# Which two down chunks of a 128-slot expert block are multiplied unsplit: the first and third in place of the second and fourth

### What is the reference?

```python
D_MODEL = 1024; N_EXPERTS = 32; TOP_K = 4; D_EXPERT = 1024

def _moe(h, w_router, b_router, w_e1, b_e1, w_e2, b_e2):
    logits = xf @ w_router + b_router
    top_val, top_idx = lax.top_k(logits, TOP_K)
    top_w = jax.nn.softmax(top_val, axis=-1)
    ...
    def expert_block(args):
        xb, e = args
        gu = xb @ w_e1[e] + b_e1[e]
        gate = jnp.minimum(gu[:, :D_EXPERT], SWIGLU_LIMIT)
        up = jnp.clip(gu[:, D_EXPERT:], -SWIGLU_LIMIT, SWIGLU_LIMIT)
        act = (up + 1) * (gate * jax.nn.sigmoid(SWIGLU_ALPHA * gate))
        return act @ w_e2[e] + b_e2[e]
    ...
```

### What does the change do?

In A blocks down chunks 8 and 10 are now multiplied raw, and 9 and 11 are split. The halves of the activations change places with them (`a32` gets the first and `a_a` the second two of each four), and ScalarE and VectorE make the copy and the subtraction for 9 and 11 at the places where they made those for 8 and 10. Blocks of 64 slots are as before.

```diff
--- before.py
+++ after.py
@@ -151,7 +151,7 @@
         return n if self.var is None else self.var * (m * self.stride) + n
 
 
-NATIVE_UP, NATIVE_DOWN = (3, 7), (9, 11)
+NATIVE_UP, NATIVE_DOWN = (3, 7), (8, 10)
 FIRST_SPLIT = (4, 5, 6, 7)
 
 
@@ -1127,8 +1127,8 @@
                 if kind == "B":
                     s.activation(a_b[:, :, 0:CAP_B], turned[:, :, 0:CAP_B], ACT.Copy).then_inc(aT_hi, 1)
                 else:
-                    s.activation(a32[:, :, :, :], turned_g[:, :, 2:4, :], ACT.Copy)
-                    s.activation(a_a[:, :, :, 0:P], turned_g[:, :, 0:2, :], ACT.Copy).then_inc(aT_hi, 1)
+                    s.activation(a32[:, :, :, :], turned_g[:, :, 0:2, :], ACT.Copy)
+                    s.activation(a_a[:, :, :, 0:P], turned_g[:, :, 2:4, :], ACT.Copy).then_inc(aT_hi, 1)
 
             def sigmoid(u, cap):
 
@@ -1152,12 +1152,13 @@
             def turn_a_up(u, x_late=False, next_x="B", y=True):
 
                 hi_w(u, 0, 1, 2, 4, 5, 6)
+                rest = [i for i in u.chunks if i >= M1]
                 hi_a(u.b, u.down)
-                hi_w(u, 8)
+                hi_w(u, rest[0])
+                rest = rest[1:]
                 if y:
                     act.wait_ge(chunk_used, u.b(MS, UP0))
                     y_copy(u.b, 2, CAP_A)
-                rest = [i for i in u.chunks if i > 8]
                 if not x_late:
                     hi_w(u, rest[0])
                     hi_x(u.b, next_x)
@@ -1183,9 +1184,9 @@
                 else:
                     act.wait_ge(chunk_used, u.b(MS, UP0))
                     y_copy(u.b, 2, CAP_A)
-                hi_w(u, 8)
+                hi_w(u, 9)
                 hi_x(u.b, "A")
-                hi_w(u, 10)
+                hi_w(u, 11)
                 act.wait_ge(chunk_used, u.used(M1 - 1))
                 up_low()
                 act.wait_ge(low_used, nb(1, 0))
@@ -1741,7 +1742,7 @@
                 if kind == "B":
                     v.tensor_tensor(a_b[:, :, CAP_B:P], turned[:, :, 0:CAP_B], a_b[:, :, 0:CAP_B].bitcast(F32), ALU.subtract).then_inc(aT_done, 1)
                 else:
-                    v.tensor_tensor(a_a[:, :, :, P:2 * P], turned_g[:, :, 0:2, :], a_a[:, :, :, 0:P].bitcast(F32), ALU.subtract).then_inc(aT_done, 1)
+                    v.tensor_tensor(a_a[:, :, :, P:2 * P], turned_g[:, :, 2:4, :], a_a[:, :, :, 0:P].bitcast(F32), ALU.subtract).then_inc(aT_done, 1)
 
             def select(b, kind):
 
@@ -1767,9 +1768,10 @@
                 lo_w(u, 0)
                 glu_out(u.b, u.down)
                 lo_w(u, 1, 2, 4, 5, 6)
+                rest = [i for i in u.chunks if i >= M1]
                 lo_a(u.b, u.down)
-                lo_w(u, 8)
-                rest = [i for i in u.chunks if i > 8]
+                lo_w(u, rest[0])
+                rest = rest[1:]
                 if not x_late:
                     lo_w(u, rest[0])
                     lo_x(u.b, next_x)
@@ -1787,10 +1789,10 @@
                 glu_out(u.b, u.down)
                 lo_w(u, 2, 3, 4, 5)
                 lo_a(u.b, u.down)
-                lo_w(u, 6, 7, 8)
+                lo_w(u, 6, 7, 9)
                 lo_x(u.b, "A")
                 select(u.b, "A")
-                lo_w(u, 10)
+                lo_w(u, 11)
                 dve.wait_ge(low_used, nb(1, 0))
                 glu_clip(u.b, CAP_B)
```

### Where does the old version spend its time?

How to read it: one execution, slowest core, us unless ns; L and a number is a source line. 1 busy time by engine, 2 the same in 40 slices (tenths; PEclk the granted TensorE clock), 3 DMA queues, 4 the chain that set the end, 5 groups by cost and what they waited for, 6 DMA issues and landing times.

```text
span 1778.0 us, 20719 instructions
## 1 busy us (share of the span) xinstructions
PE 1651.1 (93%) x6791; PEld 1207.2 (68%) x6791; DVE 1383.1 (78%) x1210; ACT 1049.7 (59%) x1040; POOL 315.4 (18%) x302
## 2 busy tenths in 40 slices
PE   2999989989899789999999999999999999999886
PEld 2777667767678466776777777767767767767653
DVE  7878755765557778889889889889889889889637
ACT  2456722655523347767767767757757757757522
POOL 1600000100000112133132132132132232222100
PEclk8999999999999699999999999999999999999997
DMA  8434246321136579999999999999999999999745
GB/s 332 114 135 149 78 160 204 100 69 48 48 136 238 233 297 392 395 393 417 388 392 416 380 392 416 379 381 420 380 378 418 377 386 413 375 376 416 288 161 225
DMA packets 112287, 519.93 MB, mean 292 GB/s; under 512 B 15671, under 2 KB 48983, under 8 KB 57938
## 3 DMA queue, kind: packets, MB, share of 16 engines
q1 hardware_dynamic: 97152, 492.99, 70.9%
q0 software_dynamic: 10208, 17.75, 2.9%
q10 hardware_dynamic: 4882, 8.60, 1.4%
HBM read 514.46 MB, written 19.66 MB: 300 GB/s over the span
## 4 chain that ended last, share of the span: by engine, by line
PE 64%; DVE 16%; issue 8%; ACT 8%; DMA 3%; ACTq 0%; DVEq 0%; POOL 0%; SPq 0%; POOLq 0%
PE ps L2196 28%; PE ps L2212 13%; PE ps L1880 9%; DVE lo L1728 7%; PE ps L2090 2%; PE ps L2102 2%; PE ps L2168 2%; ACT hi L1113 2%; PE ps L2287 2%; DMA yk<-yk_d 1%; ACT hi L885 1%; DVE acc L1261 1%; PE ps L1969 1%; PE ps L2183 1%; DVE lo L1276 1%
## 5 line engine op out<-in xcount | busy, mean ns | idle before, releaser
L1728 DVE TENSOR_TENSOR lo<-raw,hi 128x2048 fp32r<-128x2048 f32 x318 | 716.7, 2286 | 145.1 <-ACT hi L1113 145.1
L1113 ACT ACTIVATE hi<-raw 128x2048 fp32r<-128x2048 f32 x318 | 596.8, 1911 | 231.3 <-PE ps L2196 217.1
L1880 PE MATMUL ps<-hT,hi 128*128 128x512 f32 x704 | 232.9, 406 | 10.3 <-DVE qbd L1471 7.3
L2196 PE MATMUL ps<-hi,x_a 128*128 128x512 f32 x816 | 228.9, 410 | 0.0
L770 POOL TENSOR_TENSOR ticks<-eps 128x1 f32<-128x1 f32 x100 | 82.0, 820 | 726.2 <-ACT ysb L1150 699.2
L2196 PEld LDWEIGHTS ps<-hi,x_a 128*128 128x128 f32 x816 | 152.3, 190 | 39.1 <-issue 8.7
L1880 PEld LDWEIGHTS ps<-hT,hi 128*128 128x128 f32 x704 | 134.2, 191 | 46.9 <-issue 14.6
L2196 PE MATMUL ps<-hi,x_b 128*128 128x512 f32 x480 | 137.0, 407 | 4.0 <-DVE lo L1728 2.8
L1880 PE MATMUL ps<-hT,lo 128*128 128x512 f32 x352 | 138.7, 394 | 0.0
L2212 PE MATMUL ps<-raw,a 128*128 128x512 f32 x288 | 129.4, 592 | 0.0
L2196 PE MATMUL ps<-lo,x_b 128*128 128x512 f32 x480 | 129.0, 390 | 0.0
(11 more groups left out here) (359 smaller groups left out, 2498.2 us busy)
## 6 DMA issues: line engine op xcount, KB each, us to landing
raw<-w_e_dram SPq DMA_DIRECT2D x396, 1024.0 KB, 8.6
raw<-w_ada_dram SPq DMA_DIRECT2D x24, 1024.0 KB, 7.3
raw<-w_in_dram SPq DMA_DIRECT2D x15, 1024.0 KB, 5.9
raw<-w_merge_gate_dram SPq DMA_DIRECT2D x8, 1024.0 KB, 5.4
yk<-yk_d SPq DMA_DIRECT2D x4, 2048.0 KB, 15.3
raw<-w_branch_rnn_dram SPq DMA_DIRECT2D x8, 640.0 KB, 6.4
raw<-w_branch_attn_dram SPq DMA_DIRECT2D x4, 1024.0 KB, 4.9
raw<-w_out_dram SPq DMA_DIRECT2D x4, 1024.0 KB, 4.8
```

What stands on the lines that cost most here:

```text
L1113: s.activation(hi[u.slot(i)][:, :], raw[i][:, :], ACT.Copy).then_inc(hi_done, 1)
L1728: v.tensor_tensor(lo[i][:, :], raw[i][:, :], hi[u.slot(i)][:, :].bitcast(F32), ALU.subtract).then_inc(split_done, 1)
L1880: last = mm(ps[:, bank, :], wk[:, k, c0:c0 + P], acts[xa][:, k0 + k, :], start=start and k == 0 and q == 0, stop=stop and k == kn - 1 and ...
L2196: last = mm(ps[:, q, :], x_, w[:, q * 512:(q + 1) * 512], start=False, stop=i == M1 - 1, skip_group_check=True)
```

### How fast was the old version?

| | before |
|---|---|
| median of 3 runs | 1779.79 us |
| profiled execution: time, span | 1780.24 us, 1778.0 us |
| mean granted TensorE clock | 0.973 |
| busy: TensorE, VectorE, ScalarE, GpSimd | 93%, 78%, 59%, 18% |
| one copy to `hi` (L1113), one subtraction to `lo` (L1728), mean | 1.91 us, 2.29 us |
| one matmul with split operands, one with raw ones, mean (L2212) | 0.43 us, 0.59 us |
| wait of the chain for the load of `yk`, near the end, from 1731.97 us | 21.96 us |

### What did the forecast say?

TensorE was taken to set the pace in the loop over experts, so only waits could move. 14 x 0.26 = 3.6 us off 1779.8 gives about 1776 us, 8 times in 10 between 1770 and 1783.

### What happened to the run time?

Run time stayed within half a per cent, down by 0.23%.

| | before | after |
|---|---|---|
| median (14 runs each) | 1780.04 us | 1775.17 us |
| lowest to highest | 1776.24 to 1783.48 | 1774.10 to 1778.90 |
| span of the profiled execution | 1778.0 us | 1775.8 us |
| one turn of the loop (mean of 14) | 66.33 us | 66.07 us |
| the 14 turns, from the bias near 710 to that near 1637 us | 928.66 us | 925.04 us |

The ratio after to before is 0.9977, with a 95% interval of 0.9968 to 0.9986: 0.23% faster, about 4.1 us (2.5 to 5.7). Small, but clear of noise.

The account below looks back on a forecast made before the run.

Parts of the forecast that it names:

- The sum: At the 128-slot block's down-half start: removing chunk 8's wait saves 0.26 us per block, 14 times, 3.6 us.
- late start: In the loop before the change, chunk 8 starts at 1028.06 us where without a wait it could at 1027.94.
- longer matmuls: Behind the wait, chunk 8's twelve matmuls take 2.87 us where three times 0.91 is 2.73.
- Nothing for the changes between unsplit and split work: On TensorE, steps from unsplit to split work stay the same in number, so nothing was counted.
- The later buffers are slack: Next block's chunk 2 and 4 copies wait for chunks 9 and 11; chunk 4 ready at 1045.6, started 1054.53 us.
- The rival outcome: Later copies delay the next 64-slot block, 1 us per block pair: 14 us, 1794 us; slower by over 0.5%: 0.06.
- Nothing at the end of the program: In the last block the loads of yk are last, so TensorE's shorter wait gains nothing.
- that TensorE sets the pace in the loop: Inside the loop over experts, TensorE sets the pace and VectorE makes the low halves just in time.

### Why was the prediction right?

The main cause of the measured gain: in each of 14 turns of the loop TensorE no longer waits, at the start of a 128-slot block's down half, for the low half of the first chunk there (what VectorE subtracts for a split chunk). The wait and the slow restart behind it cost 0.26 us per turn, 3.6 us in all. With that wait alone put back in the changed kernel, a turn went from 66.07 us to 66.33, its length before the change, and the kernel took 1781.35 us, 1.0007 of the kernel before (0.9998 to 1.0016). With the wait alone taken away in the kernel before, by making the low half in two pieces, a turn fell from 66.33 to 66.04 us and the kernel took 1776.80 us, 0.9981 of the kernel before.

- **The sum.** The forecast counted 0.12 us of late start and 0.14 us of longer matmuls per turn, 3.6 us in all and about 1776 us. Measured: the loop is 3.62 us shorter between the two profiled executions, the median is 1775.17 us, and the ratio gives 4.1 us (2.5 to 5.7). Both terms are there: the down half's first chunk starts 0.90 us behind the pass ahead of it, not 1.03, and the down half takes 13.24 us, not 13.38.
- **Nothing for the changes between unsplit and split work.** The forecast counted these as equal in number. Whatever follows an unsplit chunk is held up by 0.4 us both before and after; the change only moves the places. Before, the bias behind the last chunk paid it (3.43 us behind that chunk's start, where 3.03 is undisturbed); after, the four matmuls behind chunk 8 pay it (1.33 us to the next start in place of 0.91). With the first and the last down chunk unsplit, so that the bias still pays 0.4 us, the turn was 66.05 us. In the first block, whose up half also ends with an unsplit chunk and where TensorE had no such wait before, nothing was gained: both halves together took 39.95 us before (27.21 + 12.74) and 39.93 after (27.59 + 12.34). Nor was anything gained where the same pair of halves as in a turn (64-slot up, 128-slot down) runs once ahead of the loop, in the same two orders but with no such wait before (the low half was there at 695.81 us, the chunk started at 696.54): from bias to bias 30.55 us before (679.21 to 709.76) and 30.58 after (680.18 to 710.76).
- **The later buffers are slack.** Chunk 9, now the first split one, has its low half at 1027.97 us and is started at 1032.27, 4.3 us later (the forecast said about 4). The forecast had chunk 4 of the next block ready at 1045.6 us for use at 1054.5. In the changed kernel its copy starts at 1041.35 us, and the subtraction ends at 1046.60, since VectorE has two others ahead of it; TensorE starts the chunk at 1054.26. One delay the forecast did not name was slack too: since the matmuls that finish the 64-slot block's up half now stand behind an unsplit chunk, VectorE begins that block's activation function at 1032.46 us in place of 1032.04. The rival outcome, in which ScalarE's later copies slow the next 64-slot block, did not come: TensorE's waits for low halves inside the up halves are 12.7 us (weight loads) and 2.8 us (matmuls) in the 14 turns, as before.
- **Nothing at the end of the program.** In the last block the first down chunk starts at 1729.12 us in place of 1734.05, 4.9 us earlier, but the span ends only 2.2 us earlier. The last chain goes through the load of `yk`, which began at 1730.56 us in place of 1731.97; TensorE's 2.06 us of waiting for that block's low half was off it.

One premise of the forecast holds only in part: that TensorE sets the pace in the loop. In the up half of the 64-slot block VectorE does, and the waits of 12.7 and 2.8 us stand there. Before the change it works there without a gap from the block's first subtraction (1005.11 us) to the one that TensorE waits for, which ends at 1028.01. The end of that stretch, in VectorE's timeline before the change:

```profile
1018.52 2.29 DVE L1728 TENSOR_TENSOR lo<-raw,hi 128x2048 fp32r<-128x2048 f32 x1
1020.72 0.68 DVE L1744 TENSOR_TENSOR a_a<-ps,a_a 128x512 fp32r<-128x512 f32 x1
1021.32 6.69 DVE L1728 TENSOR_TENSOR lo<-raw,hi 128x2048 fp32r<-128x2048 f32 x3
```

In the down half behind it VectorE has idle time again (0.84 and 0.50 us), which leaves room for TensorE's earlier start.

Making the low half in two pieces cost VectorE little: a subtraction of 1024 columns took 1.216 us, one of 2048 columns 2.286. The Trainium skill, "VectorE: DVE Perf Modes", in the section on the TRN2 errata, gives (N + 151) / 0.96 ns for a float32 tensor_tensor add; the estimates from it for these subtractions are 1.224 and 2.291 us. The trace agrees within 1%.

### What carries over to other kernels?

Where one engine prepares operands just in time for TensorE, look which operand is due at a stage's first matmul, and put work that needs no preparation there, if the operand that is due next has room: the amount of work stays the same, and the wait goes. Price such a wait by the distance between starts, at it and behind it, against that of an undisturbed group: here the late start was 0.12 us, the list of waits showed 0.4 us of idle weight loads each time (5.5 us in all), and the cost was 0.26. The same gain was had without a new order by handing over the operand in two pieces.

### What was not expected of the hardware?

- The wait of 0.12 us cost 0.26 us: twelve split matmuls behind it took 2.87 us up to the next start, where without it (low half in two pieces) they took 2.72. The raw matmuls pay for a wait as well: with the wait put back in the changed kernel eight took 3.14 us behind it, and 3.03 in the changed kernel itself.
- Behind an unsplit float32 chunk 0.4 us are lost in every case seen here: ahead of split matmuls, the bias, or another unsplit chunk. In the first block after the change the distance from one unsplit chunk to the next is 3.43 us (timeline of TensorE), though inside a chunk the eight raw matmuls run on without a break:

```profile
664.41 3.59 PE L2198 MATMUL ps<-raw,x 128*128 128x512 f32 x8
667.84 3.60 PE L2214 MATMUL ps<-raw,a 128*128 128x512 f32 x8
670.87 1.03 PE L2214 MATMUL ps<-hi,a_a 128*128 128x512 f32 x2
671.74 0.62 PE L2214 MATMUL ps<-lo,a_a 128*128 128x512 f32 x2
```

Behind the second of these the loss shows in the first pair of split matmuls, 0.87 us to the next start in place of 0.45. What causes it was not tried.
